# Stick-breaking weights of the first attention: a running product along rows in place of log sums on TensorE

### Which function is being tuned?

```python
def stick_breaking_attention(q, k, v):
    ...
        z = jnp.einsum('bhqd,bkhd->bhqk', qi, k, preferred_element_type=jnp.float32) * scale
        qpos = bi * SB_BLOCK + jnp.arange(SB_BLOCK)
        causal = kpos[None, :] < qpos[:, None]
        log_beta = jax.nn.log_sigmoid(z)
        log_1m_beta = jnp.where(causal, jax.nn.log_sigmoid(-z), 0.0)
        shifted = jnp.pad(log_1m_beta[..., 1:], ((0, 0), (0, 0), (0, 0), (0, 1)))
        tail = lax.cumsum(shifted, axis=3, reverse=True)
        w = jnp.where(causal, jnp.exp(log_beta + tail), 0.0)
        return jnp.einsum('bhqk,bkhd->bqhd', w.astype(v.dtype), v)
```

### What does the change do?

Queries stand on partitions and keys run along the row, last key first: k is stored reversed. ScalarE makes two tiles straight from the scores: `leave`, sigmoid(-z) shifted by one, and `take`, sigmoid(z). VectorE runs `leave` through a scan, state = leave * state + first_key, where first_key is a one at the first key that counts for the row. It then multiplies by `take` and writes the row back in the order of the keys. TensorE transposes the weights, three blocks of 128 for each head, ScalarE copies them out, and v is weighed as before. q and k now have a PSUM bank each, and so have their stores: q by ScalarE, k by VectorE (a product with ones). The scores and the transposes have two banks each.

```diff
--- before.py
+++ after.py
@@ -159,8 +159,9 @@
 
     row, col = np.arange(P)[:, None], np.arange(P)[None, :]
     a[:, A_ID:A_ID + P] = row == col
-    tri = (-1.0 * (row >= col), np.full((P, P), -1.0), row < col, np.where(row < col, 0.0, -FAR))
-    a[:, A_TRI:A_TRI + N_TRI] = np.concatenate(tri, 1)
+
+    first = [(P - row == i).astype(np.float32) for i in (col, col, P + col)]
+    a[:, A_TRI:A_TRI + N_TRI] = np.concatenate(first + [row < col, np.full((P, P), -1.0)], 1)
     half = DH // 2
     inv = np.float32(10000.0) ** (-np.arange(half, dtype=np.float32) / np.float32(half))
     for t in range(T):
...
@@ -224,12 +226,15 @@
         v_rows = cut(T * D).rearrange("p (t n) -> p t n", t=T)
         qT = cut(2 * SEQ).rearrange("p (b q) -> p b q", b=2)
         kT = cut(2 * SEQ).rearrange("p (b k) -> p b k", b=2)
-        za = cut(4 * 3 * P).rearrange("p (b a n) -> p b a n", b=2, a=2)
-        sp = za
+
+
+        leave = cut(2 * 3 * P).rearrange("p (a n) -> p a n", a=2)
+        take = cut(2 * 3 * P).rearrange("p (a n) -> p a n", a=2)
+        w_rows = cut(2 * 3 * P).rearrange("p (a n) -> p a n", a=2)
         wA = cut(4 * 3 * P).rearrange("p (b a n) -> p b a n", b=2, a=2)
         tri = cut(N_TRI)
-        ntri, nones, strict, capc = (tri[:, P * i:P * (i + 1)] for i in range(4))
-        maskc = strict
+        first_key = tri[:, 0:3 * P]
+        strict, nones = tri[:, 3 * P:4 * P], tri[:, 4 * P:5 * P]
         diag = cut(T * P).rearrange("p (t n) -> p t n", t=T)
         unread_a = ring[:, SCR_A + 1, 0:T * D].rearrange("p (t n) -> p t n", t=T)
         xTa = oT
...
@@ -499,6 +504,8 @@
             for _ in range(RING - N_A - 2):
                 pool.sem_inc(freed, 1)
             nc.gpsimd.memset(expo[:, :], -0.5)
+            nc.gpsimd.memset(one[:, :], 1.0)
+            nc.gpsimd.memset(leave[:, :, 0:P + 1:P], 0.0)
             nc.gpsimd.memset(qT[:, :, :], 0.0).then_inc(zeroed, 1)
             pool.wait_ge(zeroed, 1)
 
@@ -616,37 +623,34 @@
                 square(0, t)
             act.wait_ge(zeroed, 1)
 
-            def qk_store(m):
-                act.wait_ge(qk_psum, m + 1)
-                b = m % 2
+            def store_qt(m):
+                act.wait_ge(q_psum_a, m + 1)
                 if m >= 2:
                     act.wait_ge(z_psum, m - 1)
-                nc.scalar.activation(qT[:, b, :], ps[:, b, 0:SEQ], ACT.Copy, scale=SCALE)
-                nc.scalar.activation(kT[:, b, :], ps[:, b, SEQ:2 * SEQ], ACT.Copy).then_inc(qk_done, 1)
-
-            def exp_w(m):
-                act.wait_ge(arg_done, m + 1)
-                nc.scalar.activation(wA[:, m % 2, :, :], wA[:, m % 2, :, :], ACT.Exp).then_inc(w_done, 1)
-
-            for i in range(PAIRS + 1):
+                nc.scalar.activation(qT[:, m % 2, :], ps[:, 0, 0:SEQ], ACT.Copy).then_inc(qt_stored, 1)
+
+            for i in range(PAIRS + 2):
                 if i < PAIRS:
-                    qk_store(i)
-                if i >= 1:
+                    store_qt(i)
+                if 0 <= i - 1 < PAIRS:
                     m = i - 1
-                    zm = za[:, m % 2, :, :]
                     act.wait_ge(z_psum, m + 1)
+                    if m:
+                        act.wait_ge(w_done, m)
+                    for first, n in ((0, P), (P, SEQ)):
+                        last = nc.scalar.activation(leave[:, :, first + 1:first + n],
+                                                    ps[:, 2:4, first:first + n - 1], ACT.Sigmoid,
+                                                    scale=-SCALE)
+                    last.then_inc(leave_done, 1)
+                    nc.scalar.activation(take[:, :, :], ps[:, 2:4, 0:3 * P], ACT.Sigmoid, scale=SCALE
+                                         ).then_inc(take_done, 1)
+                if 0 <= i - 2 < PAIRS:
+                    m = i - 2
+                    act.wait_ge(wt_psum, m + 1)
                     if m >= 2:
-                        act.wait_ge(tail_psum, m - 1)
-                    nc.scalar.activation(zm, ps[:, 2 + 2 * (m % 2):4 + 2 * (m % 2), 0:3 * P], ACT.Abs
-                                         ).then_inc(zabs_done, 1)
-                    act.wait_ge(zabs_done, m + 1)
-                    nc.scalar.activation(zm, zm, ACT.Exp, scale=-1.0).then_inc(zexp_done, 1)
-                    if 1 <= m < PAIRS - 1:
-                        exp_w(m - 1)
-                    act.wait_ge(zexp_done, m + 1)
-                    nc.scalar.activation(zm, zm, ACT.Ln, bias=1.0).then_inc(zln_done, 1)
-            for m in (PAIRS - 2, PAIRS - 1):
-                exp_w(m)
+                        act.wait_ge(o_psum, m - 1)
+                    nc.scalar.activation(wA[:, m % 2, :, :], ps[:, 4:6, 0:3 * P], ACT.Copy
+                                         ).then_inc(wt_done, 1)
 
             def moe(layer, before):
                 gi = 1 + 3 * layer
@@ -807,35 +811,29 @@
             dve.wait_ge(params_in, 16)
             dve.wait_ge(tri_in, 16)
 
-            def both(c):
-                return bc(c.unsqueeze(1), 1, 2)
-
             for i in range(PAIRS + 3):
-                if 0 <= i - 2 < PAIRS:
-                    m = i - 2
-                    b = m % 2
-                    zb = ps[:, 2 + 2 * b:4 + 2 * b, :]
-                    dve.wait_ge(tail_psum, m + 1)
-                    if m >= 2:
-                        dve.wait_ge(o_psum, m - 1)
-                    for a in range(2):
-                        dg = zb[:, a, :].rearrange("p (k n) -> p k n", k=2)[:, :, 0:P]
-                        wd = wA[:, b, a, :].rearrange("p (k n) -> p k n", k=3)[:, 0::2, :]
-                        V.tensor_tensor(wd, dg, both(capc), ALU.min)
-                    V.tensor_scalar(wA[:, b, :, P:2 * P], zb[:, :, P:2 * P], 0.0, None, ALU.min
-                                    ).then_inc(arg_done, 1)
+                if i < PAIRS:
+
+                    dve.wait_ge(qk_psum, i + 1)
+                    if i >= 2:
+                        dve.wait_ge(z_psum, i - 1)
+                    V.tensor_tensor(kT[:, i % 2, ::-1], ps[:, 1, 0:SEQ], bc(one[:, :], 1, SEQ), ALU.mult
+                                    ).then_inc(kt_stored, 1)
                 if 0 <= i - 1 < PAIRS:
                     m = i - 1
-                    b = m % 2
-                    zb = ps[:, 2 + 2 * b:4 + 2 * b, :]
-                    dve.wait_ge(zln_done, m + 1)
-
-                    link(V.scalar_tensor_tensor(out=sp[:, b, :, :], in0=zb[:, :, 0:384], scalar=0.0,
-                                                in1=za[:, b, :, :], op0=ALU.max, op1=ALU.add))
+                    dve.wait_ge(leave_done, m + 1)
                     for a in range(2):
-                        dg = sp[:, b, a, :].rearrange("p (k n) -> p k n", k=3)[:, 0::2, :]
-                        last = V.tensor_tensor(dg, dg, both(maskc), ALU.mult)
-                    last.then_inc(sp_done, 1)
+                        last = V.tensor_tensor_scan(leave[:, a, :], leave[:, a, :], first_key, 0.0,
+                                                    ALU.mult, ALU.add)
+                    link(last)
+                    dve.wait_ge(take_done, m + 1)
+                    if m:
+                        dve.wait_ge(wt_psum, m)
+                    for first, n in ((0, P), (P, SEQ)):
+                        r = slice(first, first + n)
+                        last = V.tensor_tensor(w_rows[:, :, r][:, :, ::-1], leave[:, :, r], take[:, :, r],
+                                               ALU.mult)
+                    last.then_inc(w_done, 1)
                 if 0 <= i - 3 < PAIRS:
                     m = i - 3
                     dve.wait_ge(o_psum, m + 1)
@@ -1177,37 +1175,36 @@
                     m = i
                     wait_a(pe, 2 + m // 2)
                     pe.wait_ge(normed, 1)
-                    if m >= 2:
-                        pe.wait_ge(qk_done, m - 1)
                     w = slot(A_AT[2 + m // 2]).rearrange("p (k n) -> p k n", k=KD)
-                    for j in range(2):
+                    for j, stored in enumerate((qt_stored, kt_stored)):
+                        if m:
+                            pe.wait_ge(stored, m)
                         for k in range(KD):
                             c0 = 256 * j + P * (m % 2)
-                            last = MM(ps[:, m % 2, SEQ * j:SEQ * (j + 1)], w[:, k, c0:c0 + P], xT[:, k, :],
+                            last = MM(ps[:, j, 0:SEQ], w[:, k, c0:c0 + P], xT[:, k, :],
                                       start=k == 0, stop=k == KD - 1)
-                    last.then_inc(qk_psum, 1)
+                        last.then_inc(qk_psum if j else q_psum_a, 1)
                 if i == PAIRS:
 
                     pe.wait_ge(o_done, 4)
-                    pe.wait_ge(qk_done, PAIRS - 1)
+                    pe.wait_ge(qt_stored, PAIRS)
                     project_out(0, 0, None, 0, 4)
-                    pe.wait_ge(qk_done, PAIRS)
+                    pe.wait_ge(kt_stored, PAIRS)
```

(54 more changed lines are left out.)

### What did one profiled run look like?

How to read it: one execution, slowest core, us unless ns; L and a number is a source line. 1 busy time by engine, 2 the same in 40 slices (tenths; PEclk the granted TensorE clock), 3 DMA queues, 4 the chain that set the end, 5 groups by cost and what they waited for, 6 DMA issues and landing times.

```text
span 1115.6 us, 23639 instructions
## 1 busy us (share of the span) xinstructions
PE 905.4 (81%) x10138; PEld 556.7 (50%) x10138; DVE 136.3 (12%) x444; ACT 259.5 (23%) x577; POOL 17.9 (2%) x38
## 2 busy tenths in 40 slices
PE   8999999898868585868679998988877867685866
PEld 4788565554535352534345646555443434352533
DVE  1222330100000000000003523000000000000001
ACT  1165422322202020111102423122120202020201
POOL 0000000000000000000001100000000000000000
PEclk9999999999979999999999999999999999898988
DMA  9982369999999999999999946999999999999996
GB/s 365 428 363 88 115 260 404 430 427 429 428 428 430 427 429 428 429 429 428 429 427 426 424 180 224 428 428 428 430 427 429 428 429 428 428 430 428 429 429 278
DMA packets 31849, 433.77 MB, mean 389 GB/s; under 512 B 3536, under 2 KB 3792, under 8 KB 5584
## 3 DMA queue, kind: packets, MB, share of 16 engines
q1 hardware_dynamic: 31824, 433.42, 92.2%
HBM read 432.36 MB, written 1.05 MB: 388 GB/s over the span
## 4 chain that ended last, share of the span: by engine, by line
PE 46%; DMA 27%; SPq 20%; ACT 3%; DVE 2%; issue 2%; another core or an unknown queue 1%; DVEq 0%; POOLq 0%; ACTq 0%
DMA ring<-in_w_moe 26%; SPq L453 20%; PE ps L1319 10%; PE ps L1186 5%; PE ps L1371 5%; PE ps L1170 5%; PE ps L1111 3%; PE ps L1307 3%; PE ps L1294 3%; PE ps L1135 2%; PE ps L1395 2%; PE ps L1344 1%; PE ps L1362 1%; PE ps L1421 1%
## 5 line engine op out<-in xcount | busy, mean ns | idle before, releaser
L1319 PE MATMUL ps<-ring,xT 128*32 128x256 f32 x4096 | 272.5, 413 | 131.6 <-DMA ring<-in_w_moe 115.3
L1319 PEld LDWEIGHTS ps<-ring,xT 128*32 128x32 f32 x4096 | 131.5, 116 | 251.4 <-DMA ring<-in_w_moe 145.7
L1371 PE MATMUL ps<-ring,hT 128*32 128x256 f32 x2048 | 126.9, 389 | 33.7 <-DMA ring<-in_w_moe 22.8
L1371 PEld LDWEIGHTS ps<-ring,hT 128*32 128x32 f32 x2048 | 63.8, 111 | 79.7 <-issue 27.5
L673 ACT ACTIVATE sil<-ps 128x128 f32<-128x128 f32 x64 | 17.7, 277 | 357.3 <-PE ps L1319 357.3
L973 DVE TENSOR_TENSOR sil<-sil,ps 128x128 f32<-128x128 f32 x64 | 18.4, 288 | 601.9 <-ACT sil L673 601.9
L1294 PE MATMUL ps<-oT 32*128 32x256 f32 x1024 | 76.6, 415 | 8.1 <-ACT oT L678 8.1
L1111 PE MATMUL ps<-par 128*128 128x256 f32 x288 | 75.0, 396 | 5.9 <-ACT hT L676 5.9
L1307 PE MATMUL ps<-oT,h 128*128 128x128 f32 x512 | 74.1, 288 | 1.0 <-DVE oT L958 0.7
L1307 PEld LDWEIGHTS ps<-oT,h 128*128 128x128 f32 x512 | 61.9, 190 | 19.1 <-issue 11.2
L1294 PEld LDWEIGHTS ps<-oT 32*128 32x128 f32 x1024 | 48.4, 193 | 41.1 <-issue 23.3
(11 more groups left out here) (149 smaller groups left out, 560.0 us busy)
## 6 DMA issues: line engine op xcount, KB each, us to landing
ring<-in_w_moe SPq DMA_DIRECT2D x192, 2048.0 KB, 48.7
ring<-in_w_a SPq DMA_DIRECT2D x7, 2048.0 KB, 29.5
ring<-in_w_b SPq DMA_DIRECT2D x4, 2048.0 KB, 42.7
ring<-in_w_a SPq DMA_DIRECT2D x2, 512.0 KB, 5.6
ring<-in_w_a SPq DMA_DIRECT2D x1, 1024.0 KB, 9.1
h<-in_x SPq DMA_DIRECT2D x2, 512.0 KB, 14.3
ring<-in_w_b SPq DMA_DIRECT2D x1, 1024.0 KB, 44.2
out<-h SPq DMA_DIRECT2D x4, 256.0 KB, 2.1
```

Source lines behind the costliest of these rows:

```text
L1319: last = MM(ps[CAP * j:CAP * (j + 1), B_GU, 0:2 * P].rearrange("p (u f) -> p u f", u=2), xg[:, kk, CAP * e:CAP * (e + 1)], w[:, :, k, P * ...
L1371: last = MM(ps[CAP * c:CAP * (c + 1), B_Y, 0:256], hT[:, b, CAP * j:CAP * (j + 1)], w[:, j, 256 * c:256 * (c + 1)], start=j == 0, stop=j = ...
```

### How long did it take before?

| what | before |
|---|---|
| median of 3 runs | 1118.86 us (1118.16 to 1120.52) |
| the profiled execution: time, span | 1117.6 us, 1115.6 us |
| TensorE (PE) busy, whole span | 905.4 us, 81% |
| VectorE (DVE), ScalarE (ACT) busy | 136.3 us, 259.5 us |
| chain that ended last: PE, DMA, SyncE's queue | 46%, 27%, 20% |
| DMA rate in slices 2 to 7 of 40 (27.9 to 195.2 us) | 428, 363, 88, 115, 260, 404 GB/s |
| q and k projection, L1186, whole attention | 56.9 us in 256 records of 381 ns |
| granted TensorE clock from 0 to 200 us | 1.00 |
| ACT table loads for Exp and for Ln, from 40 to 145 us | 8 and 8, 1283 ns each |

### What was predicted before the run?

The prediction took TensorE to set the pace where the change acts: 9.0 us saved over eight pairs and a 0.72 us wait ended, 9.7 in all, less 0.4 for new small waits, giving 1109.5 us, range 1106.5 to 1112.5.

### Faster or slower?

Change in run time: -0.46%.

The kernel after takes 1114.36 us (median of 5 runs, 1112.98 to 1114.64), the kernel before 1118.86 us (median of 5 too, 1118.16 to 1120.52). The ratio is 0.9954, with a 95% interval of 0.994 to 0.9967: faster by about 4.5 us, where 9.4 us had been forecast. The span of the profiled execution is 1111.7 us after and 1115.6 us before.

What follows compares the result with a forecast made beforehand.

Steps and rivals of the forecast that it cites:

- what starts earlier ends earlier by as much: After the attention: transfers resume when the first expert half is done, so the attention's whole gain reaches the kernel's end.
- TensorE sets the pace of the attention: Attention loop: TensorE's products take 10.7 us a pair; in 20 us VectorE is busy 6.1 and ScalarE 11.7.
- 1.1 us less in each pair: Attention pairs: triangular sums of 1.95 us give way to six transposes of some 0.8 us; 9.0 us over eight pairs.
- The wait of 0.72 us before the last pair's triangular sums: End of the attention loop: the last pair's sums waited 0.72 us for VectorE; the shorter chain should end that.
- The scan on VectorE: Attention pairs: two scans of 384 elements, unpriced; each may cost about 3.5 us unseen; at 6 us, about 1144 us total.
- The 0.4 us set aside for new small waits: Attention: 0.4 us taken off the 9.7 us gain for new small waits.
- every gap of the other engines ends on a product of TensorE: Attention timeline of the kernel before: the reading given as evidence that TensorE sets the pace.
- the sum of 9.7 us: Attention: 9.0 us from eight pairs plus the ended 0.72 us wait, before 0.4 us is taken off.

### Why was the prediction wrong in size and right in direction?

The forecast was 1109.5 us, in a range of 1106.5 to 1112.5; the kernel took 1114.36 us, and the kernel before 1118.86.

**Main cause.** The change makes the attention 9.95 us shorter (the first expert product starts at 153.34 us in place of 163.29), and loses 5.8 us of it behind the first expert loop, to a stop of TensorE that has nothing to do with the attention's work. TensorE runs out of instructions there for 5.22 us. Its instructions arrive in packets of 256; the program became 99 instructions shorter, and such a block now ends nine instructions into the transposes behind the loop. The next packet starts at 580.10 us, within the stop, and TensorE goes on 1.4 us after it is in. Shown by both signs: with 24 instructions of idle filler put ahead of the loop, the kernel after took 1108.28 us and had no stop; with 156 of them, placed by the count so that a block ends ten instructions into the same transposes, the kernel before took 1125.19 us and had a stop of 5.13 us after ten instructions; the 24 alone in the kernel before left it at 1120.18 us, where before itself took 1119.38.

**The step that failed** was that the time gained in the attention reaches the end of the kernel whole ("what starts earlier ends earlier by as much"). It holds through the expert loop (the last addition starts 10.01 us earlier), and from the next attention's first q projection to the end (518.8 us against 518.5), but not between the two, where 3.40 us of transposes and hand-over became 9.20 us: 5.22 us of stop, and about 0.6 us in the rest of the transposes, for which the granted clock was 0.50, the level of 1.2 GHz, after the idle time. Of the 9.95 us, the spans of the two traces differ by 3.9. The forecast followed the data and the semaphores, and never asked what a shorter program does to the fetching of the instructions behind a loop.

The Trainium skill describes the fetching of instructions, in "Runtime: NRT & Kernel Launch", section "Instruction fetch mechanics": TensorE's instruction memory holds 2048 instructions, refilled in blocks of 256, and the cost of crossing a block is "mostly hidden". The traces agree on the block (packets of 16,384 bytes, 64 bytes for an instruction) and on a memory that holds this loop (1,156 instructions, no packet on the queue of TensorE's instructions from 200 to 560 us). On the hiding they agree but for one place: TensorE has no other stop of this kind in the kernel after, but behind the loop the crossing cost 5.22 us.

**The steps that held.**
- TensorE sets the pace of the attention. In the kernel before it waited for 0.72 us in all from 40 to 145 us. Doubling only the transposes of the weights made a pair 0.65 us longer (10.22 against 9.57) and the kernel 5.5 us slower than without the doubling, both without the stop.
- 1.1 us less in each pair: measured 1.14 (9.57 in place of 10.71), 9.1 us for eight. The forecast had 9.0 for them; its 1.1 gives 8.8, and its unrounded 1.95 less 0.8 gives 9.2. The transposes with their start took 0.81 us, forecast at 0.8.
- The wait of 0.72 us before the last pair's triangular sums disappears: the last transposes waited for nothing.
- The scan on VectorE, for which the forecast had no price, stays hidden. One scan of 384 elements took 0.946 us in the median, far below the 3.5 us from which the forecast expected to see it. VectorE was busy 7.2 us of the 20 from 80 to 100 us.
- The 0.4 us set aside for new small waits were not needed: the sum ahead of them was 9.7, the trace shows 9.95.

One reading on the way was wrong without changing the sum: that every gap of the other engines ends on a product of TensorE. From 40 to 145 us of the kernel before, VectorE's longest waits in sum, 38.4 us, ended on ScalarE's `Ln` (L647). What the sum needs is only that TensorE itself hardly waited.

Without the stop the sum of 9.7 us would have been close: the kernel after with the 24 filler instructions is 11.1 us below the kernel before of the same session, with the interval of the ratio leaving 8.6 to 13.0.

**What stays open.** The stop's mechanism is shown by its place (nine and ten instructions into the transposes behind the loop, the second as counted beforehand), by the packet that arrives in it, and by moving it in and out. Why the block behind the loop is asked for only at the exit, although the loop ran for some 400 us, no run shows. Nor does one show how far behind the exit a block's end has to lie to cost nothing: the nearest one without a stop lay 142 instructions behind the start of those transposes.

### What carries over to other kernels?

A change upstream of a long loop has a second effect besides its time: it moves the code behind the loop against the blocks in which instructions arrive. Where a gain shrinks and the trace shows an "issue" gap of some microseconds right behind a loop's exit, count the engine's instructions up to there, look for an instruction packet in the gap, and try a few filler instructions in idle time ahead of the loop. And a change that is compared with another one only by its total can be off by such a stop either way: compare the stretch that it touches, here the start of the first expert, before judging it.

### What did the runs show of the hardware?

- The first packet of TensorE's instructions behind the loop starts about 5 us after the last addition of the loop starts, in both kernels (580.10 against 574.77 us after, 589.55 against 584.78 before). What differs is whether the engine needs it by then.
- A float32 transpose of 128 by 128 is one record of TensorE, and in a row costs 0.11 to 0.13 us (six more of them made a pair 0.65 us longer, and twelve took 1.46 us with their start), where a float32 product of 128 columns is two records.
- A scan over 384 float32 elements on VectorE takes 0.946 us; an elementwise product of two tiles took 0.425 us for 256 elements and 0.684 us for 512.
- Within a stop of 5 us TensorE's granted clock fell to 0.50, 1.2 GHz, and stayed there for the first instructions behind it. With the 156 filler instructions in the kernel before it stayed into the k and v projection, which took 8.90 us in place of 7.14; in the kernel after that projection took 7.16.
